# Values of a banded attention as plain float32 products in place of three split products

### Which function is being tuned?

```python
def swa_sink_mixer(h, k, v, w_q, sinks, bias, mask, w_out):
    q = (h @ w_q).reshape(B, nb, SW_WINDOW, SW_KV_HEADS, SW_GROUP, SW_HEAD_DIM)
    kk, vv = with_prev(k), with_prev(v)          # this block of 128 keys and the one before
    logits = jnp.einsum('bntgrd,bnsgd->bngrts', q, kk).astype(jnp.float32) * scale
    logits = logits + bias...
    logits = jnp.where(mask[None, :, None, None], logits, -jnp.inf)
    m = jnp.maximum(logits.max(-1), sink)
    p = jnp.exp(logits - m[..., None])
    denom = p.sum(-1) + jnp.exp(sink - m)
    o = jnp.einsum('bngrts,bnsgd->bntgrd', p, vv.astype(jnp.float32))
    o = o / jnp.moveaxis(denom, -1, 2)[..., None]
    return o.reshape(B, S, D).astype(h.dtype) @ w_out
```

### What was edited?

The three split products of probabilities and values become one plain float32 matmul for each block of keys. The transposed probabilities are copied once, as float32, by ACT; DVE's subtraction goes, as do the low part of the values and its fill with zeros. TensorE waits for ACT's copy where it waited for DVE's subtraction. The projection work between transposes and values stays as it is, `win_out_early` too.

```diff
-                self.vh, self.vl = a("vh", [P, SB, 2, 4, HD], F32R), a("vl", [P, SB, 2, 4, HD], F32R)
+                self.v = a("v", [P, SB, 2, 4, HD])
...
-                self.pth = [a(f"pth{hh}", [P, WIN], F32R) for hh in range(2)]
-                self.ptl = [a(f"ptl{hh}", [P, WIN], F32R) for hh in range(2)]
+                self.pt = [a(f"pt{hh}", [P, WIN]) for hh in range(2)]
...
         def win_turn_pe(pe, a, j, hh):
             pe.wait_ge(a.p_ready, 2 * j + hh + 1)
             if 2 * j + hh:
-                pe.wait_ge(a.pl_ready, 2 * j + hh)
+                pe.wait_ge(a.pt_ready, 2 * j + hh)
...
         def win_values_pe(pe, a, j, hh):
-            pe.wait_ge(a.pl_ready, 2 * j + hh + 1)
+            pe.wait_ge(a.pt_ready, 2 * j + hh + 1)
...
-                v = [x[:, kb, j // 4, 2 * hh:2 * hh + 2, :].rearrange("p a d -> p (a d)") for x in (a.vh, a.vl)]
-                mm = products(pe, ps[:, 6, kb * P:kb * P + n], v[0], v[1], a.pth[hh][:, at:at + n],
-                              a.ptl[hh][:, at:at + n], hh == 0 and kb == 0, hh == 1 and kb == SB - 1,
-                              skip_group_check=True)
+                v = a.v[:, kb, j // 4, 2 * hh:2 * hh + 2, :].rearrange("p a d -> p (a d)")
+                mm = pe.matmul(ps[:, 6, kb * P:kb * P + n], v, a.pt[hh][:, at:at + n], start=hh == 0 and kb == 0,
+                               stop=hh == 1 and kb == SB - 1, skip_group_check=True)
...
         def win_pT_act(act, a, j, hh):
...
-            act.activation(a.pth[hh][:, :], flat(4, 6)[:, 0:WIN], ACT.Copy).then_inc(a.ph_ready, 1)
+            act.activation(a.pt[hh][:, :], flat(4, 6)[:, 0:WIN], ACT.Copy).then_inc(a.pt_ready, 1)
...
-        def win_pT_dve(dve, a, j, hh):
-            dve.wait_ge(a.ph_ready, 2 * j + hh + 1)
-            dve.tensor_tensor(a.ptl[hh][:, :], flat(4, 6)[:, 0:WIN], a.pth[hh][:, :].bitcast(F32),
-                              ALU.subtract).then_inc(a.pl_ready, 1)
...
         def window_dve(dve, a):
...
-            for b in range(SB):
-                dve.wait_ge(a.vh_ready, b + 1)
-                dve.tensor_tensor(a.vl[:, b, :, ::3, :], ps[:, b, 0:4 * HD].rearrange("p (t e d) -> p t e d", t=2, e=2),
-                                  a.vh[:, b, :, ::3, :].bitcast(F32), ALU.subtract).then_inc(a.v_ready, 1)
...
-            for v in (win.vh, win.vl):
-                pool.memset(v[:, :, :, :, :].bitcast(F32), 0.0).then_inc(win.padded, 1)
+            pool.memset(win.v[:, :, :, :, :], 0.0).then_inc(win.padded, 1)
```

More of the change, by code:

```diff
@@ L1205, in __init__ @@
                 self.kh_ready, self.k_ready = sem("win_kh_ready"), sem("win_k_ready")
-                self.vh_ready, self.v_ready = sem("win_vh_ready"), sem("win_v_ready")
+                self.v_ready = sem("win_v_ready")
                 self.qh_ready, self.q_ready = sem("win_qh_ready"), sem("win_q_ready")
@@ L1211, in __init__ @@
                 self.p_ready, self.pT_done = sem("win_p_ready"), sem("win_pT_done")
-                self.ph_ready, self.pl_ready = sem("win_ph_ready"), sem("win_pl_ready")
+                self.pt_ready = sem("win_pt_ready")
                 self.pv_done, self.oh_ready = sem("win_pv_done"), sem("win_oh_ready")
@@ L1313, in window_pe @@
             win_q_pe(pe, a, 1, range(KT), 6)
-            pe.wait_ge(a.padded, 2)
+            pe.wait_ge(a.padded, 1)
             for j in range(PAIRS + 1):
@@ L1369, in window_act @@
             win_split_hi(act, a, 4)
-            act.wait_ge(a.padded, 2)
+            act.wait_ge(a.padded, 1)
             act.wait_ge(w_used, first + KV_SLABS)
             for b in range(SB):
-                act.activation(a.vh[:, b, :, ::3, :], ps[:, b, 0:4 * HD].rearrange("p (t e d) -> p t e d", t=2, e=2),
-                               ACT.Copy).then_inc(a.vh_ready, 1)
+                act.activation(a.v[:, b, :, ::3, :], ps[:, b, 0:4 * HD].rearrange("p (t e d) -> p t e d", t=2, e=2),
+                               ACT.Copy).then_inc(a.v_ready, 1)
             win_split_hi(act, a, 5)
@@ L1463, in window_dve @@
                     win_max_dve(dve, a, j, 0)
-                if j:
-                    win_pT_dve(dve, a, j - 1, 0)
                 if j < PAIRS:
@@ L1468, in window_dve @@
                     win_inv_dve(dve, a, j, 0)
-                if j:
-                    win_pT_dve(dve, a, j - 1, 1)
                 if j < PAIRS:
```

### What did one profiled run look like?

How to read it: one execution, slowest core, us unless ns; L and a number is a source line. 1 busy time by engine, 2 the same in 40 slices (tenths; PEclk the granted TensorE clock), 3 DMA queues, 4 the chain that set the end, 5 groups by cost and what they waited for, 6 DMA issues and landing times.

```text
span 2713.2 us, 33021 instructions
## 1 busy us (share of the span) xinstructions
PE 2593.8 (96%) x12138; PEld 2125.8 (78%) x12138; DVE 1474.8 (54%) x2276; ACT 903.2 (33%) x1291; POOL 217.5 (8%) x201
## 2 busy tenths in 40 slices
PE   5999899999899989999999999999999998999998
PEld 4877678888677767888887888778888787788886
DVE  4556464553456655555326555476653466766644
ACT  3334242222334434222223233253331454533311
POOL 0000000000011100000002000000003164000031
PEclk8999799999999979999999999999999999999999
DMA  3111033322211103332222111223322321233332
GB/s 122 52 48 39 31 109 96 97 85 90 88 55 46 54 23 104 100 99 86 90 95 94 62 50 58 86 86 100 93 85 93 132 63 63 86 101 93 92 102 86
DMA packets 60918, 219.49 MB, mean 81 GB/s; under 512 B 6789, under 2 KB 7077, under 8 KB 60720
## 3 DMA queue, kind: packets, MB, share of 16 engines
q1 hardware_dynamic: 58752, 209.53, 24.6%
q0 software_dynamic: 2064, 8.97, 1.0%
q10 hardware_dynamic: 32, 0.02, 0.0%
HBM read 216.38 MB, written 2.12 MB: 81 GB/s over the span
## 4 chain that ended last, share of the span: by engine, by line
PE 84%; DVE 7%; ACT 4%; issue 3%; POOL 1%; DMA 0%; SPq 0%; DVEq 0%; ACTq 0%; POOLq 0%
PE ps L255 27%; PE ps L257 26%; PE ps L256 26%; PE ps L1683 2%; POOL dilated_t L1183 1%; ACT wh L241 1%; DVE wl L249 1%; PE ps L911 1%; DVE stick_left L1060 1%; PE ps L924 1%; ACT window_p L1350 1%; DVE rstd L441 0%; ACT dilated_pB L1002 0%; DVE dilated_pB L1077 0%; PE ps L1707 0%
## 5 line engine op out<-in xcount | busy, mean ns | idle before, releaser
L255 PE MATMUL ps<-xh,wh 128*128 128x512 f32 x2000 | 802.4, 401 | 15.6 <-DVE stick_qs L1172 5.7
L257 PE MATMUL ps<-xh,wl 128*128 128x512 f32 x2000 | 786.0, 393 | 0.0
L256 PE MATMUL ps<-xl,wh 128*128 128x512 f32 x2000 | 785.5, 393 | 0.0
L249 DVE TENSOR_TENSOR wl<-raw,wh 128x1024 fp32r<-128x1024 f32 x332 | 409.6, 1235 | 221.9 <-ACT wh L241 221.6
L241 ACT ACTIVATE wh<-raw 128x1024 fp32r<-128x1024 f32 x332 | 349.1, 1054 | 521.5 <-PE ps L257 504.9
L255 PEld LDWEIGHTS ps<-xh,wh 128*128 128x128 f32 x2000 | 380.8, 190 | 97.3 <-DVE wl L249 8.4
L257 PEld LDWEIGHTS ps<-xh,wl 128*128 128x128 f32 x2000 | 379.5, 190 | 81.8
L256 PEld LDWEIGHTS ps<-xl,wh 128*128 128x128 f32 x2000 | 380.9, 190 | 75.3 <-issue 0.5
L255 PE MATMUL ps<-wh,up_ah 128*128 128x512 f32 x528 | 209.5, 397 | 0.0
L257 PE MATMUL ps<-wh,up_al 128*128 128x512 f32 x528 | 209.3, 396 | 0.0
L256 PE MATMUL ps<-wl,up_ah 128*128 128x512 f32 x528 | 209.3, 396 | 0.0
(11 more groups left out here) (302 smaller groups left out, 3650.5 us busy)
## 6 DMA issues: line engine op xcount, KB each, us to landing
raw<-weights SPq DMA_DIRECT2D x388, 512.0 KB, 3.5
cst<-rows_d POOLq DMA_DIRECT2D x9, 512.0 KB, 5.1
hT<-x_t SPq DMA_DIRECT2D x8, 256.0 KB, 5.8
hgrn_mask<-levels POOLq DMA_DIRECT2D x1, 2048.0 KB, 8.2
window_bias<-bias_rows POOLq DMA_DIRECT2D x1, 2048.0 KB, 10.4
out_t<-hT SPq DMA_DIRECT2D x8, 256.0 KB, 2.2
cst<-consts SPq DMA_DIRECT2D x1, 960.0 KB, 7.9
stick_resets<-resets SPq DMA_DIRECT2D x1, 640.0 KB, 9.6
```

The costliest lines, as they stand in the source:

```text
L249: dve.tensor_tensor(wl[slot][:, :], raw[slot][:, :], wh[slot][:, :].bitcast(F32), ALU.subtract).then_inc(lo_done, 1)
L255: pe.matmul(out, w_hi, m_hi, start=first, stop=False, **kw)
L256: pe.matmul(out, w_hi, m_lo, start=False, stop=False, **kw)
L257: return pe.matmul(out, w_lo, m_hi, start=False, stop=last, **kw)
```

### What were the times without the change?

| | |
|---|---|
| time, median of 3 runs | 2716.75 us (2716.73 to 2717.94) |
| profiled execution, its own time | 2715.01 us |
| its span | 2713.2 us |
| mean granted TensorE clock | 0.974 |
| PE busy | 2593.8 us (96%) |
| PEld busy | 2125.8 us (78%) |
| DVE busy | 1474.8 us (54%) |
| ACT busy | 903.2 us (33%) |
| POOL busy | 217.5 us (8%) |

### Did it help?

About level: a run takes 0.16% less time than it did.

| | before | after |
|---|---|---|
| time, median (20 executions each, taken in turns) | 2715.98 us | 2711.61 us |
| lowest to highest | 2713.65 to 2719.48 | 2707.64 to 2716.20 |
| ratio of the two | | 0.9984, 95% interval 0.9977 to 0.9991 |
| profiled execution, its own time | 2715.01 us | 2710.65 us |
| its span | 2713.2 us | 2708.9 us |

What follows compares the result with a forecast made beforehand. TensorE was taken as nearly always busy in the window attention, waiting only for DVE's subtraction (6.7 us in 8 waits). Terms +1.6 - 1.9 - 2.0 + 0.3 = -2.0 us gave 2714.8 us, range 2711.3 to 2718.0.

Steps and rivals of the forecast that it cites:

- head of the stage: Start of the window attention: the split of the values there was taken as off the path, so no gain was counted.
- first five pairs: Window attention: ten value groups cost 1.6 us more, four waits on DVE's subtraction give back 1.9 us.
- the two rounds with little projection work (6 and 7): Too few projections cover the softmax; without the subtraction's waits TensorE comes 2.0 us earlier, limited by POOL's scaling.
- last pair: End of the window attention: the two value groups cost 0.3 us more, with no gain counted.
- a plain product of 256 columns holds TensorE for 0.43 us: Value products: plain float32 in two passes takes 0.43 us, against 0.355 us for three split products.
- this adds 0.16 us to a group: Each of 16 value groups takes 1.51 us instead of 1.36 us, 2.6 us more in all.
- a wait of 0.3 us costs about 0.45 us: First five pairs: each of four waits costs 0.3 us plus an estimated 0.15 us until TensorE is in step.
- the last pair has only costs: Last pair's two value groups: only the dearer plain products were counted, 0.3 us more.
- POOL's scaling would hold the last pair's transposes: Last pair: POOL comes about 1.2 us earlier; with 0.8 us of slack, TensorE comes 2.0 us earlier.
- the slack of 0.8 us: Last pair before the change: POOL's scaling ended at 2282.76, the transposes that need it came at 2283.58.
- the split of the values at the head is off the path: Head of the window attention: dropping the split of the values was given no term in the sum.
- The strongest way to the other side: ACT's copy comes as late as the subtraction, behind exponentials; waits stay, 2.6 us cost, 2719.3 us; no separate chance given.

### Why the forecast had the direction and half of the gain

The main cause: before the change TensorE waited in ten of the sixteen groups of value products for DVE's subtraction of the low part, and the change takes the subtraction out. The stretch meant below runs from the transposes of the second head of the first pair to the first output projection after the last values. With the subtraction alone taken out and the three split products kept, it shrank by 5.25 us, from 87.12 us to 81.87 us. With the plain products alone and the subtraction kept and waited for, it grew by 1.27 us. Both together, the change, made it 83.35 us, 3.77 us less. Another 0.63 us of the gain are at the head of the stage: POOL fills one tile with zeros where it filled two, and the fill that is gone had held up the layer norm ahead of the stage.

Rounds are counted from 0; round j has the scores of pair j and the values of the pair before. All numbers are changes in us, the last three columns measured.

| term | forecast | subtraction taken out | plain products on top | both |
|---|---|---|---|---|
| first five pairs (measured: nine of their ten groups) | +1.6 - 1.9 = -0.3 | -2.33 | +1.38 | -0.95 |
| their first group, ahead of the stretch | (in the line above) | | | +0.17 |
| the two rounds with little projection work (6 and 7) | -2.0 | -2.33 | -0.20 | -2.53 |
| last pair | +0.3 | -0.59 | +0.30 | -0.29 |
| head of the stage | 0 | | | -0.63 |
| sum | -2.0 | | | -4.2 |

The first group went from 6.51 us to 6.68 us with the projection work around it, in two traces with the same clock there. The medians differ by 4.4 us, with an interval from 2.4 to 6.2 us, so that they agree with this sum but can't bear out its tenths; these rest on single traces. The time forecast was 2714.8 us and 2711.6 us were measured. 0.8 us of that come from the starting point, which was the median of three runs (2716.75 us) and with twenty runs is 2715.98 us. The other 2.4 us are, but for 0.2 us, the misses below: 0.5 us in the first five pairs, 0.5 us in the two rounds, 0.6 us in the last pair and 0.6 us at the head. They all lie on the same side.

Point by point:

- That a plain product of 256 columns holds TensorE for 0.43 us and a group for 1.51 us, against 1.36 us split, was right: the group measured 1.51 us. The forecast spoke of two passes, after the two records that each product has in the trace. The Trainium skill, "FP8 and Floating Point Precision", section "TensorE Precision Notes", says that true FP32 takes four passes through the array; at 2.4 GHz that is an estimated 4 x 256 / 2.4 = 427 ns, and the trace agrees with its 0.43 us. The three split products of a wide block took 0.355 us. Fewer instructions were no saving.
- That this adds 0.16 us to a group was right too. Behind a wait, groups of both forms are 0.1 us longer, 1.62 us plain against 1.45 us split. The ten groups of the first five pairs cost 1.38 + 0.17 us, where 1.6 us were forecast, and the last two 0.30 us. In the two rounds between them the cost did not show: there TensorE was no longer what set the pace.
- That a wait of 0.3 us costs about 0.45 us was too little: it costs 0.58 us. The gap between the last projection and the values shrank by 0.48 us (0.71 us to 0.23 us between starts), and the first products behind a wait are spaced wider, which is another 0.1 us. With the subtraction taken out alone, a round went from 12.05 us to 11.47 us. Four such waits are the 2.33 us, where 1.9 us were forecast.
- That the last pair has only costs was wrong, and with the fill at the head it is the largest miss. The profile lists no wait there, but from the start of the last early projection's final product (2286.24 us) to the values (2286.67 us) went 0.43 us, where such a product is followed by the next after 0.23 us:

```profile
2286.24 0.40 PE L257 MATMUL ps<-wh,window_ol 128*128 128x512 f32 x1
2286.67 0.39 PE L255 MATMUL ps<-window_pth,window_vh 128*128 128x256 f32 x1
```

These are two waits of 0.2 us, hidden in the modelled ends of the matmuls, each with 0.1 us in the group behind it. Taking out the subtraction alone gave back 0.59 us here.

- That POOL's scaling would hold the last pair's transposes was right, and only the size was off. POOL came 1.75 us earlier and not 1.2 us (17.45 us after the first transposes of round 6 before, 15.70 us after). With the slack of 0.8 us used up, that is the 2.53 us. With the subtraction out and the cheaper split products kept, this stretch was no shorter (19.25 us), so it is no longer TensorE's. The forecast counted one subtraction in front of the reciprocals. By the traces the earlier start comes from the round before: there ACT's copy for the second head waited 1.30 us for transposes that stood behind values, and these for the subtraction. After the change ACT went from its exponentials straight into that copy.

```profile
2268.49 0.92 ACT L1361 ACTIVATE window_pth<-ps 128x896 fp32r<-128x896 f32 x1 [1.30 <-PE ps L1251]
```

```profile
2263.64 0.28 ACT L1352 ACTIVATE window_esink<-window_negm,window_sink 128x4 f32<-128x4 f32 x1
2263.83 0.89 ACT L1359 ACTIVATE window_pt<-ps 128x896 f32<-128x896 f32 x1
```

The first row is before the change, the others after it. Counted from the first transposes of round 6, DVE's first maxima of round 7 start 12.96 us before and 11.37 us after, which is 1.59 of the 1.75 us. No run tested this by itself.

- That the split of the values at the head is off the path was right for DVE's subtraction of them: with two fills and no such subtraction, the head (from its own first transposes to those of the first pair) took 54.01 us, with both, 53.97 us, with the clock at half speed for a while in both. But the change also drops one of POOL's two fills of 128x2048, which the forecast didn't look at. The fill ran beside DVE's scaling of the last half row of the layer norm, which took 1.18 us with it and 0.55 us without, and TensorE waited for that. With the fill put back the 0.63 us came back. The Trainium skill, "SBUF — State Buffer", section "SBUF: two separate sides", says that a DVE instruction in a two-port mode and one of GpSimd share a port pair as an exclusive lock, which the one that starts first holds for its whole instruction. The trace agrees, as the fill had started first and the scaling ended 0.27 us after it; that the scaling runs in such a mode is not seen in the trace.
- The strongest way to the other side was that ACT's copy would come as late as the subtraction had, behind the exponentials. It came late twice, for 0.8 us in all. Once (0.5 us) the copy stood behind exponentials. The other time (0.3 us) ACT was idle before it, and there was only one unit of output projection to cover it.

### What carries over to other kernels?

Price a replacement of matmuls by the time from one start to the next, not by the number of instructions: here one plain float32 product replaced three split ones and cost TensorE 0.43 us in place of 0.355 us, and paid only because it took a 1.09 us subtraction out of the chain between transposes and values. Compare spacings with and without a wait in the same way, for the idle time that the profile listed left out 0.26 us of each short wait and two waits altogether. A cost counts only where the engine that bears it sets the pace: in two rounds the dearer products cost nothing. And read the diff for what it drops outside the loop: a fill on POOL far from the place of the change was by the traces one seventh of the gain.

### What did the runs show of the hardware?

The narrow split products don't scale with their columns. Timeline of the kernel before, three products of 128 columns and what follows:

```profile
2206.95 0.22 PE L255 MATMUL ps<-window_pth,window_vh 128*128 128x128 f32 x1
2207.01 0.27 PE L256 MATMUL ps<-window_ptl,window_vh 128*128 128x128 f32 x1
2207.12 0.28 PE L257 MATMUL ps<-window_pth,window_vl 128*128 128x128 f32 x1
2207.23 0.95 PE L1251 MATMUL ps<-cst,window_p 128*128 128x128 f32 x7
```

The first gave way after 0.06 us, the second and third after 0.11 us, about as long as products of 256 columns (0.12 us). So 128 columns cost 0.28 us in split form. In plain form they cost an estimated 0.22 us, which is what three wide products of 0.43 us leave of a group of 1.51 us. Only the wide blocks are dearer plain.

A stretch at half clock behind the pause at the head of the stage came in one execution of the changed kernel and not in another (granted clock 0.83 and 1.00 from 2150 to 2160 us), and cost 1.6 us (53.39 us for 51.76 us). The length of that pause alone does not decide it, as the program was the same. Of two single traces a difference of this size proves nothing; the stretch between two instructions with the clock at full speed repeated to 0.03 us (83.35, 83.34 and 83.37 us in three traces, the last with the fill put back), and carries the argument here.

A fill by POOL does not hold up every instruction of DVE: beside the first fill the statistics of the norm (L721) took 0.70 us, as they do without one (0.69 us), while the scaling beside the second took 1.18 us for 0.55 us.
